# Triangular inverse of the gated delta rule: products that move 64 columns, and a stationary operand half cleared by GpSimd

## The chip, the cores and the metric

One core of one Trainium2 chip runs the whole program. The metric is device microseconds from launch to end. The kernel before took 3084.39 us (median of 3 runs, 3083.86 to 3089.42).

## What is computed

One step of a hybrid decoder layer for a prompt of 512 tokens and 8 samples of 4 tokens: a projection, three mixers side by side (gated convolution, sparse attention, gated DeltaNet), an output projection and a gated feed-forward part. The change lies in the gated DeltaNet of the prompt. Cut to that, the reference reads:

```python
decay = exp(where(tri_incl, gc[..., :, None] - gc[..., None, :], -inf))
kb = k * beta[..., None]
low = where(tri_strict, einsum('nbhid,nbhjd->nbhij', kb, k) * decay, 0.0)
a_mat = low + eye(C)
u = triangular_solve(a_mat, v * beta[..., None], lower=True, unit_diagonal=True)
w = triangular_solve(a_mat, kb * exp(gc)[..., None], lower=True, unit_diagonal=True)
```

The state of the delta rule then runs through the chunks with `u` and `w`. The kernel takes chunks of 128 tokens, so the prompt has 4 tiles, each with 4 heads.

## The kernel before

The program is written engine by engine; each engine runs its own list in the order in which it is written, and semaphores join the lists. The work around the change is not scheduled by anything else.

In place of the solves the kernel builds the inverse X of `a_mat` for each tile and head, and its transpose XT, by doubling blocks in 7 steps. `LEVELS` lists them as (s, t), step s = 0 to 6 outside and tile t = 0 to 3 inside, so index m = 4 s + t. At step s blocks of size 2^s on the diagonal are already inverted; a pair of neighbours becomes one block of twice the size. `nl` is the negated, decayed gram matrix, transposed. A step of a tile is, for all 4 heads:

- TensorE, `first_product(m)` (L679): `nl` as stationary operand, X as moving one, 4 matmuls of 128 columns into PSUM bank m mod 4.
- VectorE, `masked(m)` (L1621, the operation on L1624): that bank times the mask of the step, 512 elements a partition, into T1. The mask keeps the lower left block of each pair; so in T1 only the columns of the even blocks (the first of each pair) are not zero.
- TensorE, `second_product(m)` (L690): XT stationary and T1 moving, which is what is added to X, and T1 stationary and XT moving, which is what is added to XT; 8 matmuls of 128 columns into two banks. At the last step only the second half is needed, 4 matmuls.
- VectorE, `added(m)` (L1634, the operation on L1639): X and XT, which lie side by side, take both banks in one addition of 1024 elements a partition.

Step 0 is shorter: its second product is the identity, so `masked` writes X itself and `paired` (L1626) makes XT from `nl` and adds the identity to both.

TensorE's order is: first products of m = 0 to 5, then for m = 4 to 27 the first product of m + 2 followed by the second product of m. VectorE has the same lead of two. A first product waits for the addition of the same tile one step earlier (`l_x`, "level_added"), a second product for its masked T1 (`l_t1c`) and for the addition two places earlier, whose banks it reuses. T1 has 4 buffers, one for each m mod 4, which is the tile.

All of these matmuls are fp32, with a stationary operand of 128 x 128, and are issued through the helper `mm`, so that they all carry line L535 in the profile; transposes carry L539. After the inverse come `nat` (8 transposes, L659), VectorE's `scaled` (L1652) and `w_product` (L712, 4 matmuls), and then the loop over the 4 tiles with the state. GpSimd has nothing to do in this stage: in its list the copies of the convolution's last rows (L1956, L1957) are followed directly by the clears for the feed-forward part (L1963).

Of the kernel before, what the change touches and what calls it, by code (L numbers as in the profile page):

```python
# [30 lines left out]
ALU = mybir.AluOpType  # L31
# [3 lines left out]
P = 128  # L35
# [6 lines left out]
GH = 4  # L42
# [33 lines left out]
C_LEV = 512  # L76
# [55 lines left out]
def build(nc, A, O):  # L132
    ctx = ExitStack()
    with ctx:
# [28 lines left out]
        ps = ctx.enter_context(nc.psum_tensor("ps", [P, 8 * 512], F32))  # L163
# [3 lines left out]
        def sem(name):  # L167
            return ctx.enter_context(nc.semaphore(name))
# [5 lines left out]
        def bank(i, n=512, parts=P, off=0):  # L174
            return ps[0:parts, i * 512 + off:i * 512 + off + n]
# [14 lines left out]
        cst = at(CST, NCONST)  # L190
# [3 lines left out]
        ones, ident, tri = cst[:, C_ONE:C_ONE + P], cst[:, C_ID:C_ID + P], cst[:, C_TRI:C_TRI + P]  # L194
# [45 lines left out]
        W = {n: at(XN + 512 * i, 512) for i, n in enumerate(names)}  # L240
# [9 lines left out]
        XX = [at(XN + 512 * names.index("X"), 1024)] + [at(free[2 * i], 1024) for i in range(3)]  # L250

        def of(n, t):

            return f"{n}{t}" if 0 < t < 4 else n


        T1 = ("T1", "T1_odd", "CT", "CT_odd")
# [10 lines left out]
        def heads(w, n=P, parts=P):  # L268
            return W[w][0:parts, 0:GH * n].rearrange("p (h i) -> p h i", h=GH)
# [81 lines left out]

        r_rows, r_dec, r_kb, r_exp, r_gram, r_low = (sem(n) for n in (
            "decay_rows", "decay_exponents", "beta_k", "decay_exp", "grams", "grams_decayed"))
        l_t1p, l_t1c, l_t2, l_x = (sem(n) for n in (
            "level_first_product", "level_first_masked", "level_second_product", "level_added"))
        q_nat, q_vk, q_w, q_nw, q_v, q_vn, q_o, q_s, q_oc, q_n, q_rs, q_y = (sem(n) for n in (
            "kv_token_major", "kv_scaled", "w_product", "w_negated", "v_new_product", "v_new_copied",
            "o_product", "state_updated", "o_copied", "o_squares_summed", "o_rstd", "y_c_done"))
# [29 lines left out]
        LV, LVS = 7, 2  # L388
# [3 lines left out]
        GCS = Steps(g_act, ["dec", "nat", "w", "v", "vt", "o", "n"], PRE_ACT)  # L392
        GDS = Steps(g_dve, ["dec", "kb", "low", "xinit"] + sum(t2, []) + ["smul", "vm0", "y", "vm1", "add0", "vm2", "add1", "vm3", "add2", "add3"], PRE_DVE)
        LEVELS = [(s, t) for s in range(LV) for t in range(4)]


        HEADS = [(kvq[:, k], G_K, 1.0 / P, eps1) for k in (4, 5, 8, 9)]
# [135 lines left out]
        def _(e):  # L533
            def mm(out, lhsT, rhs, start=True, stop=True):
                return e.matmul(out, lhsT, rhs, start=start, stop=stop, skip_group_check=True)  # L535
# [72 lines left out]
            for k in range(KC):  # L608
                wh, wl = (w[0][:, 32 * k:32 * k + P] for w in (whi, wlo))
                for q, (w, x) in enumerate(((wh, xhi), (wh, xlo), (wl, xhi))):  # L610
# [3 lines left out]
                    last = mm(bank(5, NT - HN), w, hi, start, stop)  # L614
            last.then_inc(gates_mm, 1)
            e.wait_ge(gates_row, 1)
            for t in range(5):
                n = P if t < 4 else NS
                last = tr(bank(6, 32, n, 32 * t), gates_t[:, P * t:P * t + n])
# [18 lines left out]
            def out(b, h, cols, parts=P):  # L638
                return bank(b, cols, parts, h * cols)
# [39 lines left out]
            def first_product(m):  # L679
                s, t = LEVELS[m]  # L680
                if m == 0:
                    e.wait_ge(r_low, 4)
                if m >= 4:
                    e.wait_ge(l_x, m - 3)
                for h in range(GH):
                    x = ident if s == 0 else heads(of("X", t))[:, h]
                    last = mm(out(m % 4, h, P), heads(of("nl", t))[:, h], x)
                last.then_inc(l_t1p, 1)

            def second_product(m):  # L690
                s, t = LEVELS[m]
                e.wait_ge(l_t1c, m + 1)
                if m >= 6:
                    e.wait_ge(l_x, m - 1)
                b = 4 + 2 * (m % 2)
                first, xt = heads(T1[m % 4]), heads(of("XT", t))
                if s < LV - 1:
                    for h in range(GH):
                        mm(out(b, h, P), xt[:, h], first[:, h])
                for h in range(GH):  # L700
                    last = mm(out(b + 1, h, P), first[:, h], xt[:, h])
                last.then_inc(l_t2, 1)

            for m in range(6):
# [18 lines left out]
            for t in range(4):  # L723
# [3 lines left out]
                for h in range(GH):  # L727
                    mm(out(4, h, P), heads(of("XT", t))[:, h], heads(VB[t % 2])[:, h], True, False)
                    last = mm(out(4, h, P), heads("nwT")[:, h], heads("S")[:, h], False, True)
# [10 lines left out]
                for h in range(GH):  # L740
                    last = mm(out(6, h, P), heads(KD[t % 2])[:, h], heads("vnew")[:, h])
# [10 lines left out]
            n = NS  # L752
# [5 lines left out]
            for s in range(LVS):  # L758
                e.wait_ge(g_dve, GDS.after(f"x_{s - 1}" if s else "xinit"))
                for h in range(GH):  # L760
                    last = mm(out(0, h, n, n), heads("nl", n, n)[:, h], heads("X", n, n)[:, h])
# [4 lines left out]
                for h in range(GH):  # L766
                    last = mm(out(2, h, n, n), heads("T1", n, n)[:, h], heads("XT", n, n)[:, h])
# [3 lines left out]
            for h in range(GH):  # L771
                last = mm(out(3, h, n), heads("kbeg", P, n)[:, h], heads("XT", n, n)[:, h])
# [3 lines left out]
            for h in range(GH):  # L776
                mm(out(4, h, n), heads("vb", P, n)[:, h], heads("XT", n, n)[:, h], True, False)
                for b in range(NB):
                    last = mm(bank(4, TS, P, h * n + TS * b), S_smp[:, b, h], heads("nwT", n)[:, h, TS * b:TS * b + TS], False, b == NB - 1)
            last.then_inc(g_pe, 1)  # L780
            e.wait_ge(g_act, GCS.after("v"))
            for h in range(GH):
                last = tr(out(5, h, P, n), heads("T1", n)[:, h])
            last.then_inc(g_pe, 1)
            e.wait_ge(g_act, GCS.after("vt"))
            for h in range(GH):
                mm(out(6, h, n), heads("vnew", P, n)[:, h], heads("qk", n, n)[:, h], True, False)
                for b in range(NB):
                    last = mm(bank(6, TS, P, h * n + TS * b), S_smp[:, b, h], heads("qeg", n)[:, h, TS * b:TS * b + TS], False, b == NB - 1)
# [3 lines left out]
            for h in range(GH):  # L793
# [3 lines left out]
                for q in range(2):  # L797
                    last = mm(bank(2 * (h % 2) + q), heads("kd", P, n)[:, h], vm[h % 2][:, 512 * q:512 * q + 512])
# [39 lines left out]
            for h in range(4):  # L838
                last = mm(bank(3 + h), flip[:, 0:P], bfull[:, h])
            last.then_inc(turned_pe, 1)  # L840
            e.wait_ge(cn_c, 1)
            for h in range(4, QH):
                last = mm(bank((7, 0, 1, 2)[h - 4]), flip[:, 0:P], bfull[:, h])
# [7 lines left out]
            for r in range(4):  # L851
                for g in range(G):
                    last = mm(ps[32 * r:32 * r + 32, 1024:1024 + KEYS], fpad[:, 16 - 16 * g:48 - 16 * g], biasS[:, g], g == 0, g == G - 1)
# [5 lines left out]
            for hc in range(2):  # L859
                last = mm(bank(0, NCOL), w2[:, 0, hc], hid[:, 0, hc], hc == 0, hc == 1)  # L860
# [11 lines left out]
            for kind in range(2):  # L872
                for g in range(G):
                    for j in range(4):
                        last = tr(bank(2 * kind + g, P, P, P * j), kvq[:, 6 + 4 * kind + g, P * j:P * j + P])
# [14 lines left out]
            for i in range(4):  # L890
                n = 7 + 8 * i
# [546 lines left out]
        def _(e):  # L1438
# [137 lines left out]
            def b3(i, n, parts=P):  # L1576
                return bank(i, GH * n, parts).rearrange("p (h i) -> p h i", h=GH)
# [23 lines left out]
            def level_mask(s, n):  # L1601
                return cst[0:n, C_LEV + P * s:C_LEV + P * s + n].unsqueeze(1).broadcast_to([n, GH, n])
# [18 lines left out]
            def masked(m):  # L1621
                s, t = LEVELS[m]
                e.wait_ge(l_t1p, m + 1)
                e.tensor_tensor(heads(T1[m % 4] if s else of("X", t)), b3(m % 4, P), level_mask(s, P), ALU.mult).then_inc(l_t1c, 1)  # L1624

            def paired(m):  # L1626
                t = LEVELS[m][1]
# [6 lines left out]
            def added(m):  # L1634
                s, t = LEVELS[m]
                e.wait_ge(l_t2, m - 3)
                b = 512 * (4 + 2 * (m % 2))
                x, y = (XX[t], ps[:, b:b + 1024]) if s < LV - 1 else (W[of("XT", t)], ps[:, b + 512:b + 1024])
                e.tensor_tensor(x, x, y, ALU.add).then_inc(l_x, 1)  # L1639

            for m in range(4):
                masked(m)
# [301 lines left out]
        @block.gpsimd  # L1944
        def _(e):

            e.wait_ge(s_cst, 16 * 7)
            e.wait_ge(a_free, 1)
            e.memset(gbuf[:, :, 0:3], 0.0)
            e.tensor_copy(gbuf[:, :, 3 + TP:ROW4].rearrange("p c (b n) -> p c b n", n=SEG4)[:, :, :, 0:3], hist_g).then_inc(p_chain, 1)  # L1950
            e.wait_ge(p_chain, 1)
            e.sem_inc(gconv_in, 1)
            e.dma_start(ya_dram, zbuf).then_inc(ya_out, 16)
            for c in range(N_A):
                e.wait_ge(proj_evac, N_A + N_KVQ + c + 1)
                e.tensor_copy(tail_g[:, c, 0:3], gbuf[:, c, TP:TP + 3])  # L1956
                e.tensor_copy(tail_g[:, c, 3:27].rearrange("p (b k) -> p b k", k=3),  # L1957
                              gbuf[:, c, 3 + TP:ROW4].rearrange("p (b n) -> p b n", n=SEG4)[:, :, 4:SEG4]).then_inc(tails, 1)


            e.wait_ge(n_lo, SPLIT_0[3] + 16)
            e.wait_ge(f_in, 32)
            for q in range(2):  # L1963
                e.memset(fx[q][:, 0:2], 0.0)

            def rows(i, first=False):
                for q in range(2):
                    u = 2 * i + q
                    if not first:
                        e.wait_ge(up_conv, 3 * u - 3)  # L1970
                    segs = fx[q][:, 2 + TP:ROW3].rearrange("p (b n) -> p b n", n=SEG3)
                    e.tensor_copy(segs[:, :, 0:2], hist[:, u]).then_inc(up_hist, 1)
                for q in range(2):
                    u = 2 * i + q
                    segs = fx[q][:, 2 + TP:ROW3].rearrange("p (b n) -> p b n", n=SEG3)
                    e.wait_ge(up_evac, u + 1)
                    e.tensor_copy(tail[:, u, 0:2], fx[q][:, TP:TP + 2])  # L1977
                    e.tensor_copy(tail[:, u, 2:18].rearrange("p (b k) -> p b k", k=2), segs[:, :, 4:SEG3]).then_inc(up_tail, 1)

            rows(0, first=True)  # L1980
            with e.Fori(1, FC) as i:
                rows(i)
# [113 lines left out]
```

## Time and profile before

| what | value |
|---|---|
| median of 3 runs | 3084.39 us (3083.86 to 3089.42) |
| the profiled execution's own time | 3087.0 us |
| its span, first to last instruction | 3084.8 us |
| granted TensorE clock, mean over the span | 0.956 of full speed |
| TensorE busy (PE) | 2920.5 us, 95% |
| loads of the stationary operand busy (PEld) | 2826.4 us, 92% |
| VectorE (DVE), ScalarE (ACT), GpSimd (POOL) busy | 1125.6, 829.7, 130.2 us |
| chain that ended last | PE 72%, DVE 3%, ACT 1% |

PE is the matmul side of TensorE and PEld its loads of the stationary operand; both run side by side and their records overlap, so that a busy share of 95% says that TensorE is rarely without work and not how fast it works. PEclk, or "clock", is the share of the full TensorE clock that was granted: 1.00 is 2.4 GHz, 0.50 is 1.2 GHz. The stage of the inverse lies between 704 and 778 us from the start of the span. An fp32 matmul stands in the trace as two records.

### The profile page before, as it was taken

Reading aid. Unit: us, or ns where it says so; the run is one execution under the profiler, and the core shown is the slowest. Engines: PE = TensorE matmul, PEld = TensorE weight load, DVE = VectorE, ACT = ScalarE, POOL = GpSimd, SP = SyncE. Lnnn points to the kernel's source line nnn. Section 1 sums busy time; section 2 is a strip of 40 time slices with the busy share of each in tenths; the row PEclk is TensorE's granted clock in tenths of the full one; section 3 lists DMA queues with packets and bytes.
Section 4 is the critical chain, followed back from the end, with each engine's and each line's share of the span. In section 5 each row is a group of like instructions: output and inputs, shape, how many; then the busy total and the mean of one; then the engine's idle time right before and its main releaser. Section 6 shows DMA issues by size and latency. Waiting matters only on the chain.

```text
span 3084.8 us, 53533 instructions
## 1 busy us (share of the span) xinstructions
PE 2920.5 (95%) x21887; PEld 2826.4 (92%) x21887; DVE 1125.6 (36%) x1635; ACT 829.7 (27%) x1453; POOL 130.2 (4%) x297
## 2 busy tenths in 40 slices
PE   6999999978899788699899999999999999999999
PEld 5999999968778666699799999999999999999999
DVE  3332224427310552422444433444334443244432
ACT  3222226630202342312422212222222222122221
POOL 0000000000000000000011100111001110011100
PEclk9999999989769786899899999999999999999999
DMA  5232222210241002233122233222232222322223
GB/s 189 88 100 86 88 88 82 79 61 1 74 154 57 26 1 82 70 110 109 50 86 88 76 90 99 89 88 78 85 97 88 88 82 85 99 89 88 84 79 130
DMA packets 91780, 261.03 MB, mean 85 GB/s; under 512 B 10274, under 2 KB 27202, under 8 KB 89458
## 3 DMA queue, kind: packets, MB, share of 16 engines
q1 hardware_dynamic: 88562, 245.77, 25.0%
q10 hardware_dynamic: 2992, 13.01, 1.3%
q8 instruction: 58, 0.95, 0.1%
q0 software_dynamic: 144, 1.11, 0.1%
q14 instruction: 24, 0.20, 0.0%
HBM read 247.54 MB, written 16.50 MB: 86 GB/s over the span
## 4 chain that ended last, share of the span: by engine, by line
PE 72%; DVE 3%; ACT 1%; issue 1%; DMA 0%; SPq 0%; DVEq 0%; ACTq 0%; PEldq 0%
PE ps L535 70%; PE ps L539 1%; DVE x_whole L1455 1%; DVE x_lo L1459 1%; DVE arena L1776 0%; DVE arena L1774 0%; ACT arena L1320 0%; DMA arena<-in_state_gdn 0%; SPq L460 0%; DVE arena L1632 0%; DVE arena L1712 0%; DMA arena<-in_ffn_w 0%; ACT x_hi L1092 0%; DVE arena L1624 0%; ACT L1056 0%
## 5 line engine op out<-in xcount | busy, mean ns | idle before, releaser
L535 PE MATMUL ps<-x_hi,w_hi 128*128 128x272 f32 x4896 | 1018.5, 289 | 41.0 <-DVE w_lo L1464 23.5
L1464 DVE TENSOR_TENSOR w_lo<-w_whole,w_hi 128x1024 fp32r<-128x1024 f32 (+2 forms) x432 | 486.4, 1126 | 1451.4 <-ACT w_hi L1101 1443.0
L535 PE MATMUL ps<-x_hi,w_lo 128*128 128x272 f32 x4896 | 1009.4, 288 | 0.0
L535 PE MATMUL ps<-x_lo,w_hi 128*128 128x272 f32 x4896 | 1008.4, 288 | 0.0
L1101 ACT ACTIVATE w_hi<-w_whole 128x1024 fp32r<-128x1024 f32 (+2 forms) x432 | 422.5, 979 | 1567.7 <-PE ps L535 1565.0
L535 PEld LDWEIGHTS ps<-x_hi,w_hi 128*128 128x128 f32 x4896 | 765.9, 189 | 48.1 <-DVE w_lo L1464 24.4
L535 PEld LDWEIGHTS ps<-x_lo,w_hi 128*128 128x128 f32 x4896 | 768.2, 189 | 0.0
L535 PEld LDWEIGHTS ps<-x_hi,w_lo 128*128 128x128 f32 x4896 | 765.4, 189 | 0.0
L535 PE MATMUL ps<-arena 128*128 128x128 f32 (+15 forms) x2684 | 508.9, 358 | 85.3 <-ACT arena L1082 24.7
L535 PEld LDWEIGHTS ps<-arena 128*128 128x128 f32 (+5 forms) x2684 | 420.8, 229 | 156.7 <-issue 40.9
L535 PE MATMUL ps<-act_lo,w_hi 128*128 128x272 f32 x1408 | 290.4, 287 | 0.0
L535 PE MATMUL ps<-act_hi,w_lo 128*128 128x272 f32 x1408 | 290.4, 287 | 0.0
L535 PE MATMUL ps<-act_hi,w_hi 128*128 128x272 f32 x1408 | 290.2, 287 | 0.0
L535 PEld LDWEIGHTS ps<-act_hi,w_hi 128*128 128x128 f32 x1408 | 220.1, 188 | 0.0
L535 PEld LDWEIGHTS ps<-act_hi,w_lo 128*128 128x128 f32 x1408 | 220.0, 188 | 0.0
L535 PEld LDWEIGHTS ps<-act_lo,w_hi 128*128 128x128 f32 x1408 | 219.9, 188 | 0.0
L1902 DVE SCALAR_TENSOR_TENSOR arena<-arena 128x560 f32<-128x560 f32 x176 | 141.1, 802 | 22.6 <-DVE arena L1899 5.5
L1977 POOL COPY arena<-arena 128x2 f32 (+1 forms) x88 | 42.4, 482 | 1246.9 <-ACT arena L1416 1246.9
L539 PEld LDWEIGHTS ps<-arena 128*128 128x128 f32 (+5 forms) x291 | 40.3, 160 | 49.9 <-DVE arena L1786 23.5
L539 PE MATMUL ps<-arena 128*128 128x128 f32 (+5 forms) x291 | 50.9, 325 | 34.6 <-ACT arena L1330 20.3
L1420 ACT ACTIVATE act_hi<-act_whole 128x544 f32 (+1 forms) x44 | 29.0, 660 | 141.8 <-DVE act_whole L1909 141.8
L1320 ACT ACTIVATE arena<-arena 128x128 f32<-128x128 f32 (+3 forms) x64 | 35.4, 555 | 81.1 <-DVE arena L1776 81.0
(191 smaller groups left out, 1047.8 us busy)
## 6 DMA issues: line engine op xcount, KB each, us to landing
w_whole<-in_w_up SPq DMA_DIRECT2D x176, 512.0 KB, 3.4
w_whole<-in_w_proj SPq DMA_DIRECT2D x96, 512.0 KB, 3.7
w_whole<-in_w_dn SPq DMA_DIRECT2D x64, 384.0 KB, 3.1
w_whole<-in_w_dn SPq DMA_DIRECT2D x64, 320.0 KB, 2.9
w_whole<-in_w_o SPq DMA_DIRECT2D x32, 512.0 KB, 3.5
arena<-in_w1c SPq DMA_DIRECT2D x8, 1024.0 KB, 7.6
arena<-in_cache_kt SPq DMA_DIRECT2D x48, 128.0 KB, 3.6
arena<-in_x_t SPq DMA_DIRECT2D x4, 1088.0 KB, 16.3
```

Source lines behind the costliest of these rows:

```text
L535: return e.matmul(out, lhsT, rhs, start=start, stop=stop, skip_group_check=True)
L539: return e.transpose(out, in_, ident[0:n, 0:n])
L1101: e.activation(whi[h % 2][:, 0:n], raw[h % SLOTS][:, 0:n], ACT.Copy).then_inc(w_hi, 1)
L1320: last = e.activation(x, x, ACT.Exp, bias=mx[:, c:c + 1], accum_out=zz[:, c:c + 1])
L1420: e.activation(ahi[:, i], aw_, ACT.Copy).then_inc(act_hi, 1)
L1455: e.scalar_tensor_tensor(out=tn[k % 4], in0=src[:, k], scalar=gain[:, col + k:col + k + 1], in1=rs1, op0=ALU.mult, op1=ALU.mult).then_inc( ...
L1459: e.tensor_tensor(xlo[:, c0 + k - 1], tn[(k - 1) % 4], xhi_f[:, c0 + k - 1], ALU.subtract).then_inc(n_lo, 1)
L1464: e.tensor_tensor(wlo[h % 2][:, 0:n], raw[h % SLOTS][:, 0:n], whi_f[h % 2][:, 0:n], ALU.subtract).then_inc(w_lo, 1)
L1902: e.scalar_tensor_tensor(out=facc[q], in0=x[:, k:ROW3 - 2 + k], scalar=fw[:, u, k:k + 1], in1=facc[q], op0=ALU.mult, op1=ALU.add).then_inc ...
L1977: e.tensor_copy(tail[:, u, 0:2], fx[q][:, TP:TP + 2])
```

## The change

From step 1 on, the first product moves only the columns of X that lie in even blocks, 64 of 128, and its result fills half a bank. `masked` takes these 64 columns a head (256 elements a partition) and writes them to the even columns of T1. The second products move the 64 even columns of T1 and the 64 odd columns of XT, and both results share one bank, 256 elements each. `added` becomes two additions of 256 elements, one to the even columns of X and one to the odd columns of XT. T1 is still used whole, 128 columns, as stationary operand; its odd columns are set to zero by GpSimd, 24 memsets of 256 elements a partition with a semaphore of their own (`l_z`). `masked` from step 2 on and every second product wait for it. Step 0 is as before.

```diff
+        def cols_of(x, s, side):
+            return x.rearrange("p (n two i) -> p n two i", two=2, i=1 << s)[:, :, side]
+        def blocks(x, s):
+            return x.rearrange("p (n i) -> p n i", i=1 << s)
...
 def first_product(m):
...
                 for h in range(GH):
-                    x = ident if s == 0 else heads(of("X", t))[:, h]
-                    last = mm(out(m % 4, h, P), heads(of("nl", t))[:, h], x)
+                    if s == 0:
+                        last = mm(out(m % 4, h, P), heads(of("nl", t))[:, h], ident)
+                    else:
+                        last = mm(blocks(out(m % 4, h, P // 2), s), heads(of("nl", t))[:, h], cols_of(heads(of("X", t))[:, h], s, 0))
...
 def second_product(m):
                 e.wait_ge(l_t1c, m + 1)
+                e.wait_ge(l_z, m - 3)
                 if m >= 6:
                     e.wait_ge(l_x, m - 1)
-                b = 4 + 2 * (m % 2)
-                first, xt = heads(T1[m % 4]), heads(of("XT", t))
+                b, first, xt = 4 + m % 2, heads(T1[t]), heads(of("XT", t))
                 if s < LV - 1:
                     for h in range(GH):
-                        mm(out(b, h, P), xt[:, h], first[:, h])
+                        mm(blocks(bank(b, 64, P, 64 * h), s), xt[:, h], cols_of(first[:, h], s, 0))
                 for h in range(GH):
-                    last = mm(out(b + 1, h, P), first[:, h], xt[:, h])
+                    last = mm(blocks(bank(b, 64, P, 256 + 64 * h), s), first[:, h], cols_of(xt[:, h], s, 1))
...
 def masked(m):
-                e.tensor_tensor(heads(T1[m % 4] if s else of("X", t)), b3(m % 4, P), level_mask(s, P), ALU.mult).then_inc(l_t1c, 1)
+                if s == 0:
+                    e.tensor_tensor(heads(of("X", t)), b3(t, P), level_mask(s, P), ALU.mult).then_inc(l_t1c, 1)
+                    return
+                if s >= 2:
+                    e.wait_ge(l_t2, m - 7)
+                    e.wait_ge(l_z, m - 3)
+                dst = heads(T1[t]).rearrange("p h (n two i) -> p h n two i", two=2, i=1 << s)[:, :, :, 0]
+                src = bank(t, GH * 64).rearrange("p (h n i) -> p h n i", h=GH, i=1 << s)
+                own = cols_of(cst[:, C_LEV + P * s:C_LEV + P * s + P], s, 0).unsqueeze(1).broadcast_to([P, GH, P >> s + 1, 1 << s])
+                e.tensor_tensor(dst, src, own, ALU.mult).then_inc(l_t1c, 1)
...
 def added(m):
-                b = 512 * (4 + 2 * (m % 2))
-                x, y = (XX[t], ps[:, b:b + 1024]) if s < LV - 1 else (W[of("XT", t)], ps[:, b + 512:b + 1024])
-                e.tensor_tensor(x, x, y, ALU.add).then_inc(l_x, 1)
+                for side, x in enumerate((of("X", t), of("XT", t))):
+                    if side or s < LV - 1:
+                        x = heads(x).rearrange("p h (n two i) -> p h n two i", two=2, i=1 << s)[:, :, :, side]
+                        y = bank(4 + m % 2, 256, P, 256 * side).rearrange("p (h n i) -> p h n i", h=GH, i=1 << s)
+                        last = e.tensor_tensor(x, x, y, ALU.add)
+                last.then_inc(l_x, 1)
...
 @block.gpsimd
+            for m in range(4, len(LEVELS)):
+                s, t = LEVELS[m]
+                if s == 1:
+                    e.wait_ge(r_low, 4)
+                else:
+                    e.wait_ge(l_t2, m - 7)
+                odd = heads(T1[t]).rearrange("p h (n two i) -> p h n two i", two=2, i=1 << s)[:, :, :, 1]
+                e.memset(odd, 0.0).then_inc(l_z, 1)
```

TensorE where step 1 begins, as its list stood before (the first product of m = 6, the second of m = 4, the first of m = 7, the second of m = 5; a row names the operands, the shape of the result and the semaphores waited for):

```order
L535 MATMUL ps<-arena 128x128 [waits level_added]
L535 MATMUL ps<-arena 128x128 x3
L535 MATMUL ps<-arena 128x128 [waits level_first_masked]
L535 MATMUL ps<-arena 128x128 x7
L535 MATMUL ps<-arena 128x128 [waits level_added]
L535 MATMUL ps<-arena 128x128 x3
L535 MATMUL ps<-arena 128x128 [waits level_first_masked]
L535 MATMUL ps<-arena 128x128 x7
```

and as it stands now:

```order
L542 MATMUL ps<-arena 128x64 [waits level_added]
L542 MATMUL ps<-arena 128x64 x3
L542 MATMUL ps<-arena 128x64 [waits level_odd_columns_zeroed,level_first_masked]
L542 MATMUL ps<-arena 128x64 x7
L542 MATMUL ps<-arena 128x64 [waits level_added]
L542 MATMUL ps<-arena 128x64 x3
L542 MATMUL ps<-arena 128x64 [waits level_odd_columns_zeroed,level_first_masked]
L542 MATMUL ps<-arena 128x64 x7
```

The order and the number of the matmuls are the same; the results are half as wide, and the second products wait for GpSimd too.

VectorE at the same place, before (the masked products of m = 4 to 6, then additions and masked products in turn):

```order
L1624 TENSOR_TENSOR arena<-ps,arena 128x512 [waits level_first_product] x3
L1639 TENSOR_TENSOR arena<-arena,ps 128x1024 [waits level_second_product]
L1624 TENSOR_TENSOR arena<-ps,arena 128x512 [waits level_first_product]
L1639 TENSOR_TENSOR arena<-arena,ps 128x1024 [waits level_second_product]
L1624 TENSOR_TENSOR arena<-ps,arena 128x512 [waits level_first_product]
```

and now (128x128x2 is 128 partitions by 128 pieces of 2 elements):

```order
L1642 TENSOR_TENSOR arena<-ps,arena 128x128x2 [waits level_first_product] x3
L1659 TENSOR_TENSOR arena<-arena,ps 128x128x2 [waits level_second_product]
L1659 TENSOR_TENSOR arena<-arena,ps 128x128x2
L1642 TENSOR_TENSOR arena<-ps,arena 128x128x2 [waits level_first_product]
L1659 TENSOR_TENSOR arena<-arena,ps 128x128x2 [waits level_second_product]
L1659 TENSOR_TENSOR arena<-arena,ps 128x128x2
L1642 TENSOR_TENSOR arena<-ps,arena 128x64x4 [waits level_odd_columns_zeroed,level_second_product,level_first_product]
```

One masked product and one addition became one masked product and two additions, each on 256 elements a partition, and from step 2 on the masked product waits for GpSimd and for the second product of the step before.

GpSimd's list now, where before the second row was followed directly by the last:

```order
L1977 COPY arena<-arena 128x3 [waits proj_evacuated]
L1978 COPY arena<-arena 128x24
L1989 MEMSET arena 128x128x2 [waits grams_decayed] x4
L1989 MEMSET arena 128x64x4 [waits level_second_product] x4
L1989 MEMSET arena 128x32x8 [waits level_second_product] x4
L1989 MEMSET arena 128x16x16 [waits level_second_product] x4
L1989 MEMSET arena 128x8x32 [waits level_second_product] x4
L1989 MEMSET arena 128x4x64 [waits level_second_product] x4
L1995 MEMSET arena 128x2 [waits ffn_small_loaded,x_low_part]
```

The 24 clears stand between the convolution's copies and the feed-forward part.

## Rows read from the trace of the kernel before

**Rows 1.** The page's first line: the span.

```profile
span 3084.8 us, 53533 instructions
```

**Rows 2.** Chain of waits, 690 to 800 us: start us, us, what.

```profile
717.40 60.19 PE ps L535 x520
777.61 0.70 DVE arena L1639
...
778.35 1.11 PE ps L539 x8
...
781.43 1.22 PE ps L535 x8
```

**Rows 3.** Timeline, 700 to 785 us: start, us, engine, line, operation, [idle before <-releaser].

```profile
714.34 1.16 PE L535 MATMUL ps<-arena 128*128 128x128 f32 x8 [1.16 <-DVE arena L1632]
...
716.66 1.88 DVE L1624 TENSOR_TENSOR arena<-ps,arena 128x512 f32<-128x512 f32 x3
...
722.25 0.68 DVE L1624 TENSOR_TENSOR arena<-ps,arena 128x512 f32<-128x512 f32 x1
723.80 1.22 DVE L1639 TENSOR_TENSOR arena<-arena,ps 128x1024 f32<-128x1024 f32 x1 [0.86 <-PE ps L535]
```

**Rows 4.** Groups by shape, VectorE, 705 to 779 us: busy, mean ns | idle before.

```profile
L1639 DVE TENSOR_TENSOR arena<-arena,ps 128x1024 f32<-128x1024 f32 x20 | 24.4, 1221 | 18.9 <-PE ps L535 18.9
L1624 DVE TENSOR_TENSOR arena<-ps,arena 128x512 f32<-128x512 f32 x28 | 19.0, 684 | 2.4 <-PE ps L535 2.4
```

**Rows 5.** Slices of the stage: us, PE busy (records), PEclk, DMA share, GB/s.

```profile
714.20:717.50 3.30, 1.26 (x9) 1.00 0.01 2
717.60:720.90 3.30, 3.30 (x17) 0.50 0.00 0
...
724.40:777.00 52.60, 52.60 (x472) 1.00 0.01 1
```

**Rows 6.** Slices of later stretches with few moved columns, same columns.

```profile
997.50:1000.80 3.30, 3.30 (x32) 1.00 0.62 172
1000.90:1004.20 3.30, 3.30 (x17) 0.50 0.79 237
1192.10:1202.10 10.00, 10.00 (x49) 0.50 0.00 0
```

**Rows 7.** Groups by shape, PE, in those slices: stationary, moved, count | busy, mean.

```profile
L535 PE MATMUL ps<-arena 128*128 128x15 f32 x16 | 1.9, 262 | 0.0
L535 PE MATMUL ps<-arena 128*128 128x7 f32 x15 | 1.8, 255 | 0.0
...
L535 PE MATMUL ps<-arena 128*128 128x23 f32 x16 | 3.5, 380 | 0.0
...
L535 PE MATMUL ps<-arena 128*128 128x16 f32 x49 | 10.5, 371 | 0.0
```

**Rows 8.** Loads, slices from 724.40, 997.50 and 1192.10, in this order.

```profile
L535 PEld LDWEIGHTS ps<-arena 128*128 128x128 f32 x471 | 52.8, 192 | 0.1
...
L535 PEld LDWEIGHTS ps<-arena 128*128 128x128 f32 x31 | 3.5, 192 | 0.0
...
L535 PEld LDWEIGHTS ps<-arena 128*128 128x128 f32 x48 | 10.3, 332 | 0.0
```

**Rows 9.** Slices after the inverse, columns as in rows 5.

```profile
782.50:785.70 3.20, 2.52 (x12) 0.50 0.00 0
785.90:789.10 3.20, 3.20 (x17) 0.50 0.00 0
789.30:792.50 3.20, 3.20 (x30) 1.00 0.00 0
```

**Rows 10.** Groups by shape, VectorE, 824 to 828 us: PSUM source, 128 elements.

```profile
L1686 DVE TENSOR_TENSOR arena<-arena,ps 128x128 f32<-128x128 f32 x1 | 0.3, 265 | 0.0
```

**Rows 11.** Timeline of GpSimd near 203 us.

```profile
203.44 0.13 POOL L1949 MEMSET arena<- 128x36 f32 x1 [202.98 <-DVEq L1501]
203.50 0.50 POOL L1950 COPY arena<-arena 128x288 f32<-128x288 f32 x1
```

More of the change, by code:

```diff
@@ L353, in build @@
             "decay_rows", "decay_exponents", "beta_k", "decay_exp", "grams", "grams_decayed"))
-        l_t1p, l_t1c, l_t2, l_x = (sem(n) for n in (
-            "level_first_product", "level_first_masked", "level_second_product", "level_added"))
+        l_t1p, l_t1c, l_t2, l_x, l_z = (sem(n) for n in (
+            "level_first_product", "level_first_masked", "level_second_product", "level_added", "level_odd_columns_zeroed"))
         q_nat, q_vk, q_w, q_nw, q_v, q_vn, q_o, q_s, q_oc, q_n, q_rs, q_y = (sem(n) for n in (
```

## Prediction

> **What bounds the kernel now.** I began with the chain of waits, because only what stands on it can move the end. It runs through TensorE: in the stretch that the change touches it is a single piece, 520 matmul records in a row from 717.40 to 777.59 us [rows 2]. So a term counts only as it lengthens or shortens that piece or the few microseconds before and after it. An fp32 matmul leaves two records: `LEVELS` 1 to 6 issue 24 first products of 4 matmuls and 20 second products of 8 and 4 of 4, 272 matmuls. Three first products (24 records, the last 8 at 714.34 [rows 3]) stand before the piece and the other 260 matmuls are its 520 records.
>
> The timeline by engine says why it is one piece [rows 3, 4]: per tile VectorE does one masked product of 0.68 us and one addition of 1.22 us and then idles 0.86 us for TensorE, 2.76 us in all, so TensorE sets the pace and VectorE has slack. (Ops overlap by some 0.08 us, so the real period is 2.68.)
>
> What sets TensorE's pace is the question on which everything hangs, and the slices and the groups by shape answer it. At full clock (PEclk 1.00, 2.4 GHz) the stage starts a record every 0.112 us: 52.60 us hold 472, of which two were in flight at the edges [rows 5]. Look next at a later stretch at the same clock: 3.30 us hold 32 records [rows 6], and they move only 7 or 15 columns through the same 128x128 stationary operand [rows 7]. That is the same pace with a ninth to an eighteenth of the columns. At half clock (0.50, 1.2 GHz) the same is seen: 17 records in 3.30 us with 128 columns [rows 5], 17 in 3.30 with 23, 49 in 10.00 with 16 [rows 6, 7]; less the one or two already in flight, one every 0.213 us. What these have in common is the load of the stationary operand: 192 ns a record at full clock with 128 columns and with 7 to 15, 332 at half [rows 8]. So with a full stationary operand the record costs what its load costs, **and columns below 128 are not what is paid for.**
>
> **The change part by part.** *Narrower products.* They keep 128x128 stationary operands and so the same number of loads, 520 in the piece. At equal clock I cost halving the columns at nothing: 64 lies between 7 and 128, and both ends have the same pace. That the moved columns now stand apart (pieces of 2 to 64 elements) no row prices; from below it is nothing, and from above it would have to double the streaming time, half a load now, before it outlasted the load, so I take nothing.
>
> *The clock.* This is where I choose. The stage is entered after VectorE's long level 0: in the slice 714.20 to 717.50 TensorE is busy 1.26 of 3.30 us, and the next slice has 0.50 [rows 5]. The change leaves that wait as it is and puts less work into it (the 8 records at 714.34 move 64 columns), so the piece again begins at 1.2 GHz. Before, a slice of unbroken 128-column records at 0.50 was followed by 1.00 [rows 5], and so again at 785.90 [rows 9]. But the slice before that one, busy 2.52 of 3.20 us with the same kind of records, was followed by another at 0.50 [rows 9]. And being busy without a break is not enough: the 16-column records fill every microsecond of 10.00 at 0.50, as the 23-column ones do [rows 6]. The new stream is unbroken too, but it moves half the columns of the stream that was given 2.4 GHz, less than the interrupted slice that was not. Its nearest row from above is that interrupted slice and from below the 16-column stretch; both stayed at 0.50. So I take it that the whole piece runs at 1.2 GHz: 520 x 0.213 = 110.8 us, against 16 x 0.213 + 504 x 0.112 = 59.8 before (the first slice at 0.50, then 1.00): **+51.0 us.** The ends are 0 (it gets 1.00 as before, or -1.6 if it never loses it) and +51.0.
>
> *Entry.* `masked(4)` goes from 512 to 256 elements a partition. Rows give 684 ns at 512 [rows 4] and 265 at 128 [rows 10], so some 0.4 us; it is the last thing that the piece waits for [rows 3]: -0.3 us, ends 0 and -0.4.
>
> *VectorE inside.* Per tile it now has one masked product and two additions of 256 elements, 1.2 us in place of 1.9, beside 24 x 0.213 = 5.1 us of TensorE (2.7 at full clock). Cost nothing; the cover is TensorE's loads, and if those went, VectorE's 24 x 1.2 = 29 us would be next. Even at the 512-element price, three ops are 2.0 us and fit.
>
> *GpSimd's clears.* 24 memsets of 256 elements; a memset of 36 takes 0.13 us and a copy of 288 takes 0.50 [rows 11], my two ends. A clear may start when the tile's second product of the level before is done, and `masked` asks for it after 16 more matmuls: 32 records, 6.8 us at half clock, 3.6 at full. Nothing else stands in GpSimd's queue between its copies of the conv tails and the feed-forward part, and the four clears of level 1 wait only for the grams, done before the inverse starts. Behind a late clear would stand `masked`, then TensorE's second product. At 0.5 us none is late: nothing.
>
> *Order and PSUM.* Both second products go to one bank in place of two, alternating by tile as before, and the additions wait for the same semaphore; the banks that VectorE reads are not those being written: nothing.
>
> *After the piece.* The last addition falls from 512 to 256 elements: -0.3 us [rows 2, 4, 10]. The 8 transposes and 8 products that follow, at 1.00 before (the 0.50 begins only behind them) [rows 2, 9], now start at the clock the piece leaves behind: 16 x 0.10 = +1.6 us. From 783 us the kernel stood at 0.50 before too, and the dense slice at 785.90 brings 1.00 back in both. Later changes of clock may fall differently; I allow 3 us either way.
>
> **The sum** is 51.0 - 0.3 - 0.3 + 1.6 = +52.0 us. The profiled execution took 3087.0 us (its span 3084.8 [rows 1] and 2.2 around it), so it would become 3139.0; it lies 2.6 above the median of the runs, 3084.39, which would become 3136.4. I say **3136 us**.
>
> **The rivals.** *The clock comes up (not slower).* If the unbroken 64-column stream is granted 2.4 GHz, the piece costs 520 x 0.112 = 58.2 to 59.8 us and the kernel 3082 to 3084 us. For it: no row shows a stream of 64 columns on a full stationary operand, and this one has no gaps. Against it: it would have to climb from 0.50, and the rows above show busy streams that did not. It decides at the first slice after 717. The Trainium skill's page "TensorE: Matmul & The Clock Gate", in "Why this matters for your kernels", says to keep TensorE busy without a break to get the full clock; by that rule this rival holds. The trace contradicts it for narrow streams: 10.00 of 10.00 us busy at 0.50 [rows 6]. Chance 0.08.
>
> *Columns are paid after all (faster).* If a 64-column record cost half a 128-column one, the piece would take 520 x 0.056 = 29 us at full clock, where VectorE's 29 us is as long, and the kernel some 30 us less, 3054; at half clock 520 x 0.107 = 55.6, 3081. Against it stand 7, 15, 16 and 23 columns at the pace of 128. The same page's section "Back-to-back issue gap" gives a spacing for an isolated stream that shrinks with the columns, which would make 64 columns about half of 128, while it warns that loads enter too. The trace sides with the warning. Chance 0.03.
>
> *The clock comes up part of the way.* Some levels at 0.50 and some at 1.00, as the attention stage does: half of 51 us, 3110. Against it: the stream is the same from the first level to the sixth. Chance 0.05.
>
> *GpSimd becomes the pace.* It decides when a clear takes over 4.6 us (24 of them against 110.8 us), nine times the copy of 288; at 6 us, 144 us for the piece, 3169. Chance 0.01.
>
> **How the numbers follow.** The forecast has 0.83. Its own spread is the 3 us of later clock changes, 3 us between runs (3083.9 to 3089.4) and 2 to 4 us if the first or last slice of the piece differs or strided reads cost a little: 3126 to 3147. That range leaves out the four rivals, 17 in 100, and little else. About 0.2%, 6.2 us here, is what a measurement of this kernel can tell from no change. Faster by more: the columns case, 0.03. Within: the clock coming up, 0.08. Slower: the forecast, the mixed case and GpSimd, 0.89.
>
> **What would show it.** In the profile after: the chain's piece from 717 us should have some 520 records and last about 111 us; the slices inside it should show PEclk 0.50 from about 717.6 to the end, TensorE and its loads busy throughout, 16 record starts in 3.4 us; VectorE's idle before its additions should grow to about 4 us, put down to TensorE; GpSimd should show 24 memsets of 0.1 to 0.5 us that nobody waits for. The tail after the inverse should have its former length but for 1.6 us. I am wrong if the slices show 1.00 (then the time is within 0.2%), if records start faster than every 0.213 us at 0.50 (then columns are paid), or if VectorE waits for POOL.

## The result, and the profile after

The change makes the kernel slower: 3137.77 us (median of 4 runs, 3135.09 to 3141.77) against 3086.9 us before (4 runs, 3083.86 to 3090.04), a ratio of 1.0165 with an interval of [1.0149, 1.0182]. The forecast was 3136 us, in a range of 3126 to 3147. The profiled execution after took 3139.69 us, 52.7 more than the one before; its span is 3137.9 us and its mean granted clock 0.938, where it was 0.956.

The chain of waits of the kernel after, 690 to 870 us, to be laid beside [rows 2] (start us, us, what):

```profile
719.49 0.35 DVE arena L1642
719.89 111.21 PE ps L542 x520
831.12 0.43 DVE arena L1659
...
831.60 1.98 PE ps L546 x8
...
835.54 2.09 PE ps L542 x8
```

The piece of 520 records is still one piece, and it lasts 111.21 us where it lasted 60.19: +51.02 us in one row. The transposes and the products behind it take 1.98 and 2.09 us where they took 1.11 and 1.22. VectorE's last addition between them fell from 0.70 to 0.43.

The slices of the same stretch say why, beside [rows 5] (us, PE busy (records), PEclk, DMA share, GB/s):

```profile
715.90:719.10 3.20, 1.10 (x8) 1.00 0.01 3
719.30:722.60 3.30, 2.71 (x13) 0.50 0.00 0
722.70:828.40 105.70, 105.70 (x498) 0.50 0.00 1
...
838.80:842.00 3.20, 3.20 (x17) 0.50 0.00 0
842.20:845.40 3.20, 3.20 (x31) 1.00 0.00 0
```

The stage is entered as before: a slice in which TensorE has little to do, and 0.50 in the next. What differs is what follows. Before, the first full slice at 0.50 was followed by 1.00. Now TensorE is busy for 105.70 of 105.70 us and stays at 1.2 GHz to the end; the records start every 105.70 / 496 = 0.213 us (498 less the two in flight at the edges). The clock returns at 842 us, behind a full slice of the next stage.

The groups by shape in the kernel after (busy us, mean ns | idle before), TensorE from 722.7 to 828.4 us, the others from 705 to 836:

```profile
L542 PEld LDWEIGHTS ps<-arena 128*128 128x128 f32 x497 | 106.1, 333 | 0.0
L542 PE MATMUL ps<-arena 128*128 128x64 f32 x498 | 106.4, 420 | 0.0
...
L1659 DVE TENSOR_TENSOR arena<-arena,ps 128x256 f32<-128x256 f32 x44 | 16.7, 418 | 65.0 <-PE ps L542 65.0
L1642 DVE TENSOR_TENSOR arena<-ps,arena 128x256 f32<-128x256 f32 x24 | 10.0, 424 | 20.4 <-PE ps L542 20.4
L1989 POOL MEMSET arena<- 128x256 f32 x24 | 7.4, 316 | 223.8 <-DVE arena L1604 118.1 <-PE ps L542 105.7
```

A load of the stationary operand lasts 333 ns, as in [rows 8] at 0.50; loads overlap, and together they fill the stretch (497 in 106.1 us). VectorE's idle time in these rows is all put down to TensorE. GpSimd's clears take 316 ns each, and GpSimd is the one that waits. One period of the timeline after (start us, us, engine, line, operation, [idle before <-releaser]) shows the same beside [rows 3]:

```profile
725.31 0.42 DVE L1642 TENSOR_TENSOR arena<-ps,arena 128x256 f32<-128x256 f32 x1 [0.95 <-PE ps L542]
728.72 0.75 DVE L1659 TENSOR_TENSOR arena<-arena,ps 128x256 f32<-128x256 f32 x2 [2.99 <-PE ps L542]
728.75 0.31 POOL L1989 MEMSET arena<- 128x256 f32 x1 [4.81 <-PE ps L542]
```

VectorE does 1.17 us of work a tile and idles for 0.95 + 2.99 us.

### The profile page after: what moved, and what is told of

It reads as the page before. It is cut to its first block, busy times and chain, and to the rows that moved or that the text cites. A ratio compares the mean times of both kernels' runs of the same rounds, so it can differ in the third digit from the quotient of the medians.

```text
span 3137.9 us, 53599 instructions
## 1 busy us (share of the span) xinstructions
PE 2973.1 (95%) x21887; PEld 2879.9 (92%) x21887; DVE 1110.3 (35%) x1655; ACT 830.2 (26%) x1453; POOL 137.3 (4%) x321
## 3 DMA queue, kind: packets, MB, share of 16 engines
q0 software_dynamic: 144, 1.11, 0.1%
## 4 chain that ended last, share of the span: by engine, by line
PE 72%; DVE 3%; ACT 1%; issue 0%; DMA 0%; SPq 0%; DVEq 0%; ACTq 0%; PEldq 0%
PE ps L542 71%; PE ps L546 1%; DVE x_whole L1464 1%; DVE x_lo L1468 1%; DVE arena L1797 0%; DVE arena L1795 0%; DMA arena<-in_state_gdn 0%; ACT arena L1329 0%; SPq L467 0%; DVE arena L1650 0%; DVE arena L1733 0%; DMA arena<-in_ffn_w 0%; ACT x_hi L1101 0%; ACT L1065 0%; DVE x_lo L1885 0%
## 5 line engine op out<-in xcount | busy, mean ns | idle before, releaser
L542 PE MATMUL ps<-arena 128*128 128x128 f32 (+16 forms) x2684 | 562.5, 386 | 84.6 <-ACT arena L1091 23.1
L542 PEld LDWEIGHTS ps<-arena 128*128 128x128 f32 (+5 forms) x2684 | 475.3, 257 | 155.8 <-issue 41.3
L546 PEld LDWEIGHTS ps<-arena 128*128 128x128 f32 (+5 forms) x291 | 40.0, 159 | 49.7 <-DVE arena L1807 24.2
```

The source lines that it names most:

```text
L546: return e.transpose(out, in_, ident[0:n, 0:n])
```

## The experiments

Two claims of the prediction were open after this. One is that the narrow products are slow for the clock alone and not by themselves: no run had 64 columns at 2.4 GHz. The other is the reason for the clock: that the stream is too thin to climb from 0.50, with the entry left as it was. The expectations call this theory A; its rivals put the cost into the narrow stream itself, whatever its entry, or into GpSimd's clears and the work on columns that stand apart. The extra matmuls of the experiments (`filler`) multiply two constants into a PSUM bank that is free at that point, and nothing reads their result.

### The entry filled with work

To the changed kernel, 13 unused matmuls of 128 columns are added in TensorE's two waits at the start of step 1:

```diff
+            def filler(n):
+                for _ in range(n):
+                    mm(bank(7, P), ident, tri)
...
             for m in range(4, len(LEVELS)):
+                if m == 4:
+                    filler(6)
                 if m + 2 < len(LEVELS):
                     first_product(m + 2)
+                if m == 4:
+                    filler(7)
                 second_product(m)
```

> The changed kernel with 13 extra matmuls of 128 columns (6 ahead of the first product of m = 6, 7 ahead of the second product of m = 4) that fill TensorE's two waits of some 1.5 us before the inverse's long piece; their results are used by nobody. Theory A (a record costs what its load costs, and the narrow stream only keeps the clock that it starts with): the piece starts at PEclk 1.00 and stays there, 520 records at 0.112 us, 58 us instead of 111; the kernel about 3137.8 - 53 = 3085 us, the time of before. Theory B (a 64-column record with its strided operand costs 0.213 us of itself): the piece stays at 111 us, the kernel 3138 us or slightly more. Theory C (the wait for GpSimd's clears paces the stage): 3138 us. If A holds for the load but the narrow stream cannot hold the full clock either, PEclk falls back to 0.50 within the piece and the time stays near 3130 to 3138 us.

Measured: 3084.07 us (10 runs, 3081.06 to 3088.61) against 3086.95 before, ratio 0.9993 [0.9984, 1.0003]. The chain of this kernel, its slices, and its groups in the second slice:

```profile
719.30 58.29 PE ps L542 x520
```

```profile
716.20:719.50 3.30, 3.23 (x28) 1.00 0.01 2
719.60:777.50 57.90, 57.90 (x520) 1.00 0.01 1
```

```profile
L542 PE MATMUL ps<-arena 128*128 128x64 f32 x517 | 57.9, 275 | 0.1
...
L542 PEld LDWEIGHTS ps<-arena 128*128 128x128 f32 x515 | 57.6, 192 | 0.0
```

The slice ahead of the piece is now nearly full (3.23 of 3.30 us), 1.00 holds from there to the end of the piece, and the same 520 narrow records take 58.29 us in place of 111.21. So the narrow records are not slow by themselves: at 1.00 they start every 0.112 us, as the 128-column ones of [rows 5] do. They are not faster either. And a stream that stays at 0.50 for 105.70 us once it is there holds 1.00 for 57.90 us when it begins there.

### All products wide again, clears and narrow VectorE work kept

```diff
-    last = mm(blocks(out(m % 4, h, P // 2), s), heads(of("nl", t))[:, h], cols_of(heads(of("X", t))[:, h], s, 0))
+    last = mm(out(m % 4, h, P), heads(of("nl", t))[:, h], heads(of("X", t))[:, h])
...
-    mm(blocks(bank(b, 64, P, 64 * h), s), xt[:, h], cols_of(first[:, h], s, 0))
+    mm(out(b, h, P), xt[:, h], first[:, h])
...
-    last = mm(blocks(bank(b, 64, P, 256 + 64 * h), s), first[:, h], cols_of(xt[:, h], s, 1))
+    last = mm(out(b + 1, h, P), first[:, h], xt[:, h])
```

VectorE reads from the wide results the same 64 columns a head as in the changed kernel.

> The changed kernel with all its products moving 128 columns again into whole banks; GpSimd's clears, their waits, the narrow masked product and the two narrow additions on VectorE stay. Theory A: the stream brings the clock back after its first slices, the piece lasts about 60 us and the kernel is at the time of before, 3084 to 3088 us. Theory B: the same, since the strided narrow operands are gone. Theory C: the clears are still there, so 3138 us.

Measured: 3086.75 us (10 runs), ratio 0.9997 [0.9987, 1.0006]. The chain and the slices of this kernel:

```profile
718.45 59.97 PE ps L542 x520
```

```profile
718.80:722.00 3.20, 3.20 (x17) 0.50 0.00 0
722.20:776.70 54.50, 54.50 (x491) 1.00 0.01 1
```

With the clears, their waits and VectorE's 256-element operations in place, the piece is as long as before (60.19). These edits cost nothing; the 51 us hang on the narrow products themselves. This run alone does not say on what in them: wide operands are also in one piece again, where most of the narrow ones stand apart. The kernel after says it. At the last step the 64 columns are one piece, and the last 48 records are all of that step:

```profile
820.90:831.00 10.10, 10.10 (x48) 0.50 0.00 0
```

They start at the pace of the others, and the clock stays at 0.50. So the gaps between the pieces don't explain it; that fewer columns are moved is what is left.

### Only the first products wide, only the second products wide

The first kernel takes the first line of the edit above, the second one the other two. Of the 12 matmuls of a tile and step, 4 are wide in the one and 8 in the other.

> The changed kernel with only the first products moving 128 columns (4 of 12 matmuls a tile), the second products 64. Theory A: number of records unchanged; at 0.50 the piece lasts 111 us, at 1.00 58 to 60 us and nothing in between unless the clock changes on the way. The stream moves four thirds of the columns of the changed kernel; its nearest row is still the interrupted slice at 0.50, so I expect it to stay at 0.50: 3137 us. Theory B: a third of the records becomes cheap again, 173 x 0.10 = 17 us less: 3120 us. Theory C: 3138 us.

> The changed kernel with only the second products moving 128 columns (8 of 12 matmuls a tile), the first products 64. Theory A: the piece lasts 111 us at 0.50 or about 60 us at 1.00; the stream lies between the one that got the clock back (128 columns throughout) and the changed one, and no row says to which side it falls; I put 0.6 on 1.00, 3086 us, and 0.4 on 0.50, 3138 us. Theory B: two thirds of the records become cheap again, 35 us less: 3103 us. Theory C: 3138 us.

Measured: with the first products wide 3088.83 us (10 runs), ratio 1.0009 [0.9999, 1.0019]; with the second ones wide 3086.65 us (10 runs), 0.9997 [0.9987, 1.0006]. The second came out on the likelier of its two sides (its piece lasts 59.97 us). The first is a **miss**: 3137 was expected. Its slices:

```profile
719.30:722.60 3.30, 2.54 (x12) 0.50 0.00 0
722.70:726.00 3.30, 3.30 (x17) 0.50 0.00 0
726.10:729.40 3.30, 3.30 (x31) 1.00 0.00 0
729.50:780.60 51.10, 51.10 (x460) 1.00 0.01 1
```

and what its second slice moved:

```profile
L542 PE MATMUL ps<-arena 128*128 128x64 f32 x9 | 2.2, 398 | 0.0
L542 PE MATMUL ps<-arena 128*128 128x128 f32 x8 | 2.0, 434 | 0.0
```

One slice more at 0.50 than the all-wide kernel, the first of them with a wait in it, and then 1.00: behind a full slice with 9 records of 64 columns and 8 of 128. All 10 runs of this kernel lie between 3086.22 and 3092.37 us, and all 4 of the changed one between 3135.09 and 3141.77, so neither is the chance of one execution. That the narrow stream is slow holds for the change as it is, and not for every stream that moves fewer columns than the one before.

### A burst in the middle, a stall in the middle

The same stream should then be found at both speeds in one execution. Into the changed kernel goes a burst of 20 unused wide matmuls ahead of the second product of m = 12, the entry left slow; and into the kernel with the filled entry a stall on VectorE ahead of `masked(14)`, seven reductions whose results nothing reads (the first edit stands in TensorE's loop over m, the second in VectorE's):

```diff
+                if m == 12:
+                    for _ in range(20):
+                        mm(bank(7, P), ident, tri)
```

```diff
+                if m == 12:
+                    for i in range(7):
+                        e.tensor_reduce(rz[:, i:i + 1], cst[:, 0:1408], AX, ALU.max)
```

> The changed kernel with 20 extra matmuls of 128 columns in one burst in the middle of the inverse's long piece, ahead of the second product of m = 12 (192 of the 520 records done); the results are used by nobody, the entry is not filled. Theory A: the piece starts at 0.50 with 0.213 us a record, the burst brings the clock to 1.00, and the same 64-column stream then runs at 0.112 us to the end: 328 x 0.10 = 33 us less, some 6 us for the burst, so about 3111 us. If what the filled entry gave was something other than the clock (the start's order, say), the rest stays at 0.213 us and the kernel takes about 3145 us.

> The changed kernel with the filled entry (13 extra matmuls), and in addition 7 reductions of some 1.5 us each on VectorE ahead of the masked product of m = 14, which make TensorE wait for some 5 us in the middle of the piece; nobody uses their results. Theory A: up to the wait 1.00 and 0.112 us a record, behind it 0.50 and 0.213 us to the end of the piece, for the last 288 records: 288 x 0.10 = 29 us and the wait's 5, about 3118 us. If the narrow stream recovers the clock by itself after a wait: about 3090 us.

Measured, one run each: 3112.18 us with the burst and 3118.28 us with the stall. The slices with the burst:

```profile
719.30:760.00 40.70, 40.11 (x188) 0.50 0.00 0
760.20:763.50 3.30, 3.30 (x17) 0.50 0.00 0
763.60:766.90 3.30, 3.30 (x32) 1.00 0.02 5
767.00:801.00 34.00, 34.00 (x307) 1.00 0.00 1
```

The slices with the stall, and TensorE's row behind it in the timeline:

```profile
718.60:742.40 23.80, 23.73 (x213) 1.00 0.01 1
...
745.90:749.20 3.30, 0.00 (x0) 1.00 0.00 0
749.40:752.70 3.30, 0.05 (x1) 0.50 0.00 0
752.80:810.70 57.90, 57.90 (x272) 0.50 0.00 1
```

```profile
752.65 3.68 PE L542 MATMUL ps<-arena 128*128 128x64 f32 x16 [7.17 <-DVE arena L1667]
```

Where the burst stands, 0.50 gives way to 1.00, and the narrow records behind it keep 1.00: 307 in 34.00 us. The stall, a wait of 7.17 us (some 5 were planned), drops it, and the narrow records behind it never get it back: 272 in 57.90 us in this slice, 288 in 61.72 us to the end of the piece. That is the same instruction stream at both speeds and in both orders, by what came before it. The sizes fit as far as one run can say. The wait and 288 records at 0.50 in place of 1.00 put the end of the piece at 814.37 us, 36.8 later than in the profile of the filled entry (777.59). The run's time lies 34.2 above the median of the filled entry, 3084.07, whose 10 runs lie up to 7.6 us apart.

The Trainium skill's page "TensorE: Matmul & The Clock Gate" says in "Why this matters for your kernels" to leave no long idle gaps between bursts of matmuls, and to keep TensorE busy to get the full clock. The run with the stall agrees with the first. The second is not enough here: the kernel after is busy for 105.70 of 105.70 us at 0.50.

### Both kernels with the entry and the exit filled

If the narrow products are worth nothing at full clock, filling the same waits in both kernels must make them equal. To the fillers at the entry come 7 matmuls behind `nat(0)` and 2 behind `w_product(0)`:

```diff
             nat(0, 0).then_inc(q_nat, 1)
+            filler(7)
             w_product(0)
+            filler(2)
```

> The kernel before with the same 13 extra matmuls at the entry of the piece and 9 more behind it (7 between the transposes and the first w product, 2 behind that), all in waits of TensorE. Theory A: the slice at 0.50 at the entry (1.6 us) and the two behind the piece (some 3.4 us) go: 5 us less than before, 3082 us. If clock slices that short are paid back later: 3087 us.

> The changed kernel with the 13 extra matmuls at the entry and the 9 behind the piece. Theory A: as the kernel before with the same fillers, since at one clock 64 columns cost what 128 do; the narrow masked product at the entry gives 0.3 us and the last addition 0.3: 3081 to 3082 us, no difference between the two that can be measured. If narrow columns gave something at full clock, this one would be ahead by more than that.

Measured: the kernel before, filled, 3083.72 us (11 runs), ratio 0.9994 [0.9985, 1.0003]; the changed one, filled, 3082.9 us (11 runs), 0.9989 [0.998, 0.9998]. The pieces in their chains, the wide one first:

```profile
719.58 58.56 PE ps L535 x520
```

```profile
717.29 58.29 PE ps L542 x520
```

At 1.00 halving the moved columns shortens 520 records by 0.27 us in all. The whole kernels are equal within what these runs tell apart (the two intervals overlap; that of the changed kernel ends just short of 1). The gain of 5 us expected of the filled kernel before came out as 2, which the interval does not tell from nothing; where the rest would have gone was not followed up.

### Fillers in the attention too

The attention of the prompt has short waits and ran in part at 0.50. In both filled kernels, 8 unused matmuls at every fourth of its steps:

```diff
                 if s < len(ATT):
                     score(s)
+                if s % 4 == 0 and 4 <= s < len(ATT):
+                    e.wait_ge(a_m, s)
+                    for _ in range(8):
+                        mm(bank(6, P), ident, tri)
```

> The changed kernel with the fillers at the entry and behind the piece, and with 7 times 8 extra matmuls of 128 columns in the prompt attention, in the wait of some 2.5 us that TensorE has once a head; nobody uses their results. Theory A: of the attention's 41 us at 0.50 the most go; where TensorE is the bound a microsecond at 0.50 costs half of itself, so 10 to 18 us less: 3065 to 3073 us, a ratio to the kernel before of 0.994 to 0.997. If ScalarE and VectorE set the pace of the attention once TensorE is faster, or the fillers delay the transposes, 0 to 5 us: 3078 to 3083 us.

> The kernel before with the same fillers at the entry, behind the piece and in the attention. Theory A: the same time as the changed kernel with them, 3065 to 3073 us, within 2 us: at full clock the narrow products give and cost nothing. If narrow products gave something once the clock is held, the changed kernel would be ahead by more.

Measured: the changed kernel 3067.49 us (5 runs, 3063.05 to 3070.7), ratio 0.9937 [0.9923, 0.9951]; the kernel before 3068.48 us (5 runs), 0.9946 [0.9933, 0.996]. VectorE's row of the scores, one instruction for each of the attention's 32 steps, gives the length of the stage (its first and last start); in the changed kernel with entry and exit filled, and with the attention filled as well:

```profile
L1805 DVE TENSOR_TENSOR arena<-ps,arena x32: 418/821/1226, 1020.6 to 1156.0; 128x256 f32<-128x256 f32 x8, 128x512 f32<-128x512 f32 x8, 128x768 f32<-128x768 f32 x8, 128x1024 f32<-128x1024 f32 x8
```

```profile
L1809 DVE TENSOR_TENSOR arena<-ps,arena x32: 416/822/1226, 1022.1 to 1140.9; 128x256 f32<-128x256 f32 x8, 128x512 f32<-128x512 f32 x8, 128x768 f32<-128x768 f32 x8, 128x1024 f32<-128x1024 f32 x8
```

135.4 us became 118.8, with 56 matmuls more to do. The slices of these two kernels from the first to the last start give the reason:

```profile
1020.60:1156.00 135.40, 117.39 (x604) 0.86 0.00 1
```

```profile
1022.10:1140.90 118.80, 113.07 (x716) 1.00 0.00 1
```

The 112 records more are the 56 matmuls, and the granted clock went from 0.86 to 1.00. The two kernels with a filled attention beat both of the kernels compared, and they are again equal to each other: the gain is that of the fillers, and the narrow products have no part in it.

## Why the prediction was right

**What bounds the stage** (a record costs what its load costs): right. With 64 columns, records start every 0.213 us at 0.50, as with 16, 23 and 128, and every 0.112 us at 1.00, as with 7, 15 and 128. The rival by which columns are paid after all falls with the filled entry: at 1.00 the piece would have had 29 us and has 58.29. That the price is the load's, and not one that every record has, was argued from equal spacings. Two rows of the kernel before show it (timeline; the stationary operand stands as partitions*columns, the moved one behind it):

```profile
820.15 3.62 PE L535 MATMUL ps<-arena 32*128 32x32 f32 x16 [2.95 <-DVE arena L1665]
824.76 1.06 PE L535 MATMUL ps<-arena 128*32 128x32 f32 x16 [1.00 <-DVE arena L1686]
```

Both move 32 columns, and the granted clock is 0.50 in both (slices 820.20 to 823.70 and 824.80 to 825.70). With 128 stationary columns 16 records take 3.62 us; with 32 stationary columns, on more partitions, they take 1.06.

**The clock** (the whole piece at 1.2 GHz, +51.0 us): right, +51.02. This was the choice on which the sign hung, and the runs bear out its two halves: the stage loses the clock at the entry, since filling the entry gives all of it back; and the stream does not climb by itself, since it stayed at 0.50 for 105.70 us after the entry and 57.90 us after the stall. **The argument for it was weaker than its outcome.** It ordered streams by how much they move, with the interrupted slice of [rows 9] as the nearest row; by that order the stream with wide first products was expected to stay at 0.50, and the one with wide second products was left open. Both climbed. What parts the first of them from the changed kernel these runs don't measure. The nearest row was right for the change by a margin that I could not have known, and to that extent the choice was lucky.

**Entry** (some 0.4 us for the narrow masked product): right, 424 ns. **VectorE inside** (hidden; idle of about 4 us a tile): right, 3.94. **GpSimd's clears** (0.1 to 0.5 us each, waited for by nobody): right, 316 ns, and no idle time of another engine is put down to GpSimd; the run with all products wide shows it a second time.

**After the piece** (-0.3 for the last addition, +1.6 for the 16 instructions behind it): right; 0.43 us against 0.70, and 0.87 us more for the transposes and as much for the products, +1.74.

**The sum**: 51.02 + 1.74 - 0.26 - 0.27 = 52.2 us by the measured pieces, against 52.7 between the two profiled executions and 53.1 between their spans. That the rest is so small is a balance of larger shifts outside the change. Level 0 started 3.46 us later after (708.17 us) than before (704.71), ahead of anything that the change touches, and its first product took 1.38 us where it took 2.09. So the kernel after was 55.0 us behind at the end of the products that follow the inverse (837.63 against 782.65), and 1.9 of them were gone at the end of the span. The prediction allowed 3 us for such shifts.

The rivals by which the clock comes up, in whole or in part, are what happens when the entry is filled or a burst comes in the middle. The change as it stands does neither.

## What to carry to other kernels

Before narrowing a moved operand, ask what the record pays for: with a full fp32 stationary operand it was the load, and 64 columns cost what 128 did. The thinner stream had little to win here (0.27 us in 520 records at 1.00) and 51 us to lose: look at the slice ahead of it, and whether it would have to win the clock back by itself. Where TensorE's waits are short and it drops to 0.50 behind them, matmuls that nobody uses, put into those waits, are worth a try, first in the stage where the slices show most time at 0.50.

## What the runs showed of the hardware that was not expected

The same unbroken stream of 64-column matmuls has two lasting speeds: 1.00 for 57.90 us when it begins at 1.00, and 0.50 for 105.70 us when it begins at 0.50. A burst of 20 wide matmuls moved it up, and a wait of 7.17 us moved it down, each seen in one run.

With one wide matmul in three, the stream climbed from 0.50 behind its first full slice, where the 64-column one never did. What quantity decides was not settled.

Unused work made the program faster: 56 + 22 matmuls took the changed kernel from 3137.77 us to 3067.49, and the kernel before from 3086.63 (9 runs beside these) to 3068.48.
